# Tokens to and from the experts through two DRAM buffers, in a two-layer transformer trunk

### What does this kernel compute?

```python
def moe_swiglu(x, router, w1, w3, w2):
    logits = (x @ router).astype(jnp.float32)
    top_val, top_idx = lax.top_k(logits, TOP_K)          # TOP_K = 2
    wts = jax.nn.softmax(top_val, axis=-1)
    comb = jnp.sum(jax.nn.one_hot(top_idx, N_EXPERTS, dtype=jnp.float32) * wts[..., None], axis=-2).astype(x.dtype)
    y = jnp.zeros_like(x)
    for e in range(N_EXPERTS):
        y = y + comb[..., e:e + 1] * swiglu(x, w1[e], w3[e], w2[e])
    return y

def trunk_layer(x, cvec, lp, layer, ctx):
    mod = (jax.nn.silu(cvec) @ lp['ada_w'] + lp['ada_b']).reshape(*cvec.shape[:-1], 1, 6, D_MODEL)
    sh1, sc1, g1, sh2, sc2, g2 = (mod[..., i, :] for i in range(6))
    y, new_ctx = mixer(rms_norm(x, lp['norm1_g']) * (1 + sc1) + sh1, lp, layer, ctx)
    x = x + g1 * y
    h = rms_norm(x, lp['norm2_g']) * (1 + sc2) + sh2
    if layer % 2 == 0:
        f = swiglu(h, lp['ffn_w1'], lp['ffn_w3'], lp['ffn_w2'])
    else:
        f = moe_swiglu(h, lp['moe_router'], lp['moe_w1'], lp['moe_w3'], lp['moe_w2'])
    return x + g2 * f, new_ctx
```

### Which lines change?

Two DRAM buffers hold one row per place in a job. GpSimd computes the two rows of every token and writes its features there once, by four indirect DMAs; each job but the first loads its 128 rows with one DMA and turns them by eight fp32 transposes. A job's result is stored as rows. After the store of the last job but one, GpSimd gathers the two result rows of each token, weighs, gates and adds them to `x`; only the last job is scattered by a product with `pickT`. Job 0 still gathers by product, now in fp32 and in one part. Both buffers are zeroed in layer 0, behind its second norm. The gate rows of the feed-forward part are built before the norm instead of behind it, the tokens are transposed before the position sums, and GpSimd makes the softmax weights. The output leaves in four halves by SyncE's queue. In layer 0 VectorE makes the first residual before it splits tiles of the feed-forward block.

```diff
             def load_expert(job, expert):
...
+                    if j == 3:
+                        load_rows_of(job)
+                    if j == 4:
+                        store_rows_before(job)
...
+            def load_rows_of(job):
+                sp.wait_ge(S["scattered"], 64)
+                sp.wait_ge(S["xg_psum"], job + 1)
+                sp.dma_start(xg_tok[:], xrows[bass.ds(job * P + P, P), :]).then_inc(S["xg_in"], 16)
+
+            def store_rows_before(job):
+                sp.wait_ge(S["ye_ready"], job * 2 + 2)
+                sp.dma_start(yrows[bass.ds(job * P, P), :], ye_sb[:]).then_inc(S["y_rows"], 16)
...
+            for i in range(2 * G):
+                half, g = i // G, i % G
+                y = (OUT["y_prompt"], OUT["y_sample"])[g]
+                sp.wait_ge(S["y_half"], i + 1)
+                sp.dma_start(y[0][:, 512 * half:512 * half + 512], x[:, g, 512 * half:512 * half + 512]).then_inc(
+                    S["y_stored"], 16)
```

GpSimd:

```diff
+                if l == 0:
+                    for i in range(JOBS + 1):
+                        pool.dma_start(xrows[P * i:P * i + P, :], T["tables"][:, C_ZERO:C_ALL]).then_inc(
+                            S["x_zeroed"], 16)
+                    for i in range(JOBS + 1):
+                        pool.dma_start(yrows[P * i:P * i + P, :], T["tables"][:, C_ZERO:C_ALL]).then_inc(
+                            S["y_zeroed"], 16)
...
+            for c in range(2):
+                for g in range(G):
+                    pool.indirect_dma_start(xrows, row_of(c, g), h_tok[:, g, :], None).then_inc(S["scattered"], 16)
...
+            n_jobs = pool.value_load(job_int[0:1, 0:1], min_val=NE, max_val=JOBS)
+            pool.wait_ge(S["y_rows"], n_jobs * 16 + 16)
...
+            for c in range(2):
+                for g in range(G):
+                    pool.indirect_dma_start(y_tok[:, c, g, :], None, yrows[0:(JOBS + 1) * P, :], row_of(c, g),
+                                            element_offset=P * D).then_inc(
+                        S["y_got"], 16)
+            pool.wait_ge(S["y_got"], 64)
+            pool.wait_ge(S["gb_sb"], 8)
+            for g in range(G):
+                for c in range(2):
+                    chain(pool.tensor_scalar(y_tok[:, c, g, :], y_tok[:, c, g, :], w[:, g, c:c + 1], None, ALU.mult))
+                chain(pool.tensor_tensor(y_tok[:, 0, g, :], y_tok[:, 0, g, :], y_tok[:, 1, g, :], ALU.add))
+                chain(pool.tensor_tensor(y_tok[:, 0, g, :], y_tok[:, 0, g, :], gbc[:, g, :], ALU.mult))
+                pool.tensor_tensor(x[:, g, :], x[:, g, :], y_tok[:, 0, g, :], ALU.add).then_inc(S["x2_ready"], 1)
```

ScalarE and VectorE, at the start of a job and behind the last:

```diff
+                        esplit(t0e + 1)
+                        act.wait_ge(S["xg_psum"], e + 1)
+                        act.copy(xg_hi[:], B[:, 2:4, :].rearrange("p b (k t) -> p (b k) t", t=P)).then_inc(
+                            S["xg_hi_ready"], 1)
                         esplit(t0e + HI)
-
                         act.wait_ge(S["tile_used"], e * N_EXP + t0e)
-                        act.copy(ye_hi[:], X[:, 2:4, :].rearrange("p b n -> p (b n)")).then_inc(S["ye_hi_ready"], 1)
+                        act.wait_ge(S["y_rows"], e * 16 + 16)
+                        act.copy(ye_sb[:, 0:512], X[:, 2, :]).then_inc(S["ye_ready"], 1)
...
-                            if j == 0:
-                                accumulate(e)
-                            if j == 3:
-                                dve.wait_ge(S["pickT_psum"], e + 1)
-                                pick_job(e + 1)
...
-                        gathered_lo(e * 2 + 3)
                         esplit(t0e + N_EXP)
-                    output_lo(n_jobs)
-                    accumulate(n_jobs)
-                    dve.wait_ge(S["ys_used"], n_jobs * 2 + 4)
-                    residual(1)
+                    dve.wait_ge(S["x2_ready"], 2)
+                    for i in range(2 * G):
+                        half, g = i // G, i % G
+                        cs = slice(512 * half, 512 * half + 512)
+                        out = (silu_e, hid_e)[half][:, g, :]
+                        dve.wait_ge(S["ys_psum"], i + 1)
+                        chain(dve.scalar_tensor_tensor(out, B[:, 2 * g + half, :], rtmp[:, g, 294:295], gbc[:, g, cs],
+                                                       ALU.mult, ALU.mult))
+                        dve.tensor_tensor(x[:, g, cs], x[:, g, cs], out, ALU.add).then_inc(S["y_half"], 1)
```

TensorE:

```diff
                 pe.wait_ge(S["gb_sb"], 4 * l + 2)
+                gate_rows(1)
+                pe.wait_ge(S["gb_sb"], 4 * l + 4)
                 norm_T(4 * l + 2)
...
-                    pe.wait_ge(S["pick_ready"], 2)
-                    pe.wait_ge(S["h_tok_lo"], 2)
-                    gather(0)
-                    gather(1)
+                    pe.wait_ge(S["h_tok_ready"], 2)
+                    pe.wait_ge(S["pick_ready"], 2)
+                    for k in range(KT):
+                        for g in range(G):
+                            ins = pe.matmul(B[:, 2 + k // 4, (k % 4) * P:(k % 4 + 1) * P], h_tok[:, g, k * P:(k + 1) * P],
+                                            pick[:, g, :], start=(g == 0), stop=(g == G - 1))
+                    ins.then_inc(S["xg_psum"], 1)
...
-                            if j == 0:
-                                scatter(e)
-                            if j == 1:
-                                for g in range(G):
-                                    ins = pe.transpose(X[:, 2, g * P:(g + 1) * P], pick[:, g, :].bitcast(F32), ident)
-                                ins.then_inc(S["pickT_psum"], 1)
-                        pe.wait_ge(S["pickT_sb"], e + 1)
+                        pe.wait_ge(S["ye_ready"], e * 2 + 2)
                         for i in range(N_EXP_DN):
...
                             if i == 4:
-                                pe.wait_ge(S["pick_ready"], e * 2 + 4)
-                                gather(0)
-                            if i == 6:
-                                gather(1)
+                                pe.wait_ge(S["xg_in"], e * 16 + 16)
+                                for k in range(KT):
+                                    ins = pe.transpose(B[:, 2 + k // 4, (k % 4) * P:(k % 4 + 1) * P],
+                                                       xg_tok[:, k * P:(k + 1) * P], ident)
+                                ins.then_inc(S["xg_psum"], 1)
...
-                    scatter(n_jobs)
```

More of the change, by code:

```diff
@@ L572, in load_expert @@
                     tt += 1
+            sp.wait_ge(S["y_zeroed"], 16 * (JOBS + 1))
+            sp.dma_start(yrows[(JOBS + 1) * P:(JOBS + 1) * P + 1, :], T["tables"][0:1, C_ZERO:C_ALL]).then_inc(
+                S["y_rows"], 16)
             with sp.Fori(0, NE) as e:
@@ L695, in _ @@
                     load_b_weights(1)
+                else:
+                    pool.wait_ge(S["a_on"], 4)
+                    pool.dma_start(router[:], T["moe_router"][0].rearrange("(k p) e -> p k e", p=P)).then_inc(
+                        S["router_in"], 16)
+                    pool.dma_start(etab[:], T["tables"][:, C_IOTA:C_ZERO]).then_inc(S["router_in"], 16)
                 pool.wait_ge(S["kv_stored"], 32 * (l + 1))
@@ new lines, in _ @@
+            pc, tri = rtmp[:, :, 56:64], tab[:, C_TRI:C_TRI + 64].rearrange("p (e j) -> p e j", j=8)
+            orank, n_all = rtmp[:, 0, 104:112], rtmp[:, 1, 105:106]
+            dd, ot, row_e = rtmp[:, 0, 112:120], rtmp[:, :, 272:280], rtmp[:, :, 280:288]
+            chosen = rtmp[:, :, 16:32].rearrange("p g (c e) -> p g c e", e=8)
+            each = rtmp[:, :, 256:272].rearrange("p g (c e) -> p g c e", e=8)
+            rows = rtmp[:, :, 288:290]
+            four = [P, G, 2, 8]
+            pool.wait_ge(S["jobs_ready"], 1)
@@ new lines, in _ @@
+            chain(pool.tensor_tensor(row_e, row_e, pc, ALU.add))
+            chain(pool.tensor_tensor(row_e, row_e, ot, ALU.add))
+            chain(pool.tensor_tensor(each, chosen, row_e.unsqueeze(2).broadcast_to(four), ALU.mult))
+            chain(pool.tensor_tensor(each[:, :, :, 0:4], each[:, :, :, 0:4], each[:, :, :, 4:8], ALU.add))
+            chain(pool.tensor_tensor(each[:, :, :, 0:2], each[:, :, :, 0:2], each[:, :, :, 2:4], ALU.add))
+            chain(pool.tensor_tensor(rows.unsqueeze(3), each[:, :, :, 0:1], each[:, :, :, 1:2], ALU.add))
@@ new lines, in _ @@
+            ex, w = rtmp[:, :, 80:81], rtmp[:, :, 82:84]
+            base, late, comb_last, pos_last = (rtmp[:, 1, 116:117], rtmp[:, :, 290:292], rtmp[:, :, 294:295],
+                                               rtmp[:, :, 295:296])
+            part, w_last = rtmp[:, :, 292:294], rtmp[:, :, 296:298]
+            pool.wait_ge(S["r_exp"], 1)
+            chain(pool.tensor_scalar(w[:, :, 0:1], ex, 1.0, None, ALU.add))
+            for g in range(G):
+                chain(pool.tensor_tensor(w[:, g, 0:1], w[:, g, 0:1], neg_half[:, 0:1], ALU.pow))
@@ new lines, in _ @@
```

(70 more changed lines are left out.)

177 lines of the change are left out of this document (77 added, 100 removed).

### What did one profiled run look like?

How to read it: one execution, slowest core, us unless ns; L and a number is a source line. 1 busy time by engine, 2 the same in 40 slices (tenths; PEclk the granted TensorE clock), 3 DMA queues, 4 the chain that set the end, 5 groups by cost and what they waited for, 6 DMA issues and landing times.

```text
span 1931.4 us, 22643 instructions
## 1 busy us (share of the span) xinstructions
PE 1798.8 (93%) x8484; PEld 1428.4 (74%) x8484; DVE 1367.8 (71%) x1081; ACT 1106.7 (57%) x1033; POOL 146.8 (8%) x177
## 2 busy tenths in 40 slices
PE   5989988799989898687999999999999999999996
PEld 2867756688877667466888888888888888888885
DVE  1775655555458645545888888888888888888885
ACT  2545443443344354424777777777677776777773
POOL 2430102000007110100000000000000000000000
PEclk7999998899999999985999999999999999999998
DMA  9656576455545565630999999999999999999993
GB/s 332 220 187 237 199 284 208 131 180 190 171 129 196 174 212 191 229 131 28 348 351 349 363 342 355 360 342 358 339 358 363 349 351 349 348 359 345 353 361 126
DMA packets 227718, 521.25 MB, mean 270 GB/s; under 512 B 8836, under 2 KB 15480, under 8 KB 227664
## 3 DMA queue, kind: packets, MB, share of 16 engines
q1 hardware_dynamic: 224640, 513.65, 75.7%
q0 software_dynamic: 2672, 6.72, 1.1%
q10 hardware_dynamic: 352, 0.15, 0.0%
HBM read 518.22 MB, written 2.26 MB: 269 GB/s over the span
## 4 chain that ended last, share of the span: by engine, by line
PE 81%; DVE 11%; ACT 3%; DMA 2%; issue 2%; POOL 1%; SPq 0%; DVEq 0%; ACTq 0%
PE B L1724 19%; PE B L1725 18%; PE B L1726 18%; PE X L1724 5%; PE X L1726 5%; PE X L1725 5%; DVE lo L1155 3%; DVE conv L1312 2%; PE B L2116 2%; PE B L1788 1%; PE X L2159 1%; DMA raw<-in_w_in 1%; DVE yacc L1657 1%; ACT hi L726 1%; DMA raw<-in_ada_w 1%
## 5 line engine op out<-in xcount | busy, mean ns | idle before, releaser
L1155 DVE TENSOR_TENSOR lo<-raw,hi 128x2048 fp32r<-128x2048 f32 (+2 forms) x443 | 1001.4, 2278 | 242.8 <-ACT hi L726 240.3
L726 ACT CAST hi<-raw 128x2048 fp32r<-128x2048 f32 (+2 forms) x443 | 841.3, 1904 | 426.3 <-PE B L1726 322.2
L1724 PE MATMUL B<-hi,xg_hi 128*128 128x512 f32 x896 | 359.1, 401 | 7.4 <-DVE lo L1155 6.6
L1725 PE MATMUL B<-lo,xg_hi 128*128 128x512 f32 x896 | 350.2, 391 | 0.0
L1726 PE MATMUL B<-hi,xg_lo 128*128 128x512 f32 x896 | 350.2, 391 | 0.0
L1724 PE MATMUL B<-hi,hT_hi 128*128 128x512 f32 (+2 forms) x704 | 275.4, 391 | 14.0 <-DVE lo L1155 9.2
L1725 PE MATMUL B<-lo,hT_hi 128*128 128x512 f32 (+2 forms) x704 | 269.4, 383 | 0.0
L1726 PE MATMUL B<-hi,hT_lo 128*128 128x512 f32 (+2 forms) x704 | 269.0, 382 | 0.0
L1724 PEld LDWEIGHTS B<-hi,xg_hi 128*128 128x128 f32 x896 | 168.6, 188 | 55.1 <-DVE lo L1155 22.2
L1726 PEld LDWEIGHTS B<-hi,xg_lo 128*128 128x128 f32 x896 | 168.4, 188 | 36.7
L1725 PEld LDWEIGHTS B<-lo,xg_hi 128*128 128x128 f32 x896 | 168.8, 188 | 32.7
(11 more groups left out here) (318 smaller groups left out, 1609.2 us busy)
## 6 DMA issues: line engine op xcount, KB each, us to landing
raw<-in_moe_w SPq DMA_DIRECT2D x336, 1024.0 KB, 5.1
raw<-in_ada_w SPq DMA_DIRECT2D x48, 1024.0 KB, 6.1
raw<-in_w_in SPq DMA_DIRECT2D x48, 1024.0 KB, 5.1
raw<-in_ffn_w SPq DMA_DIRECT2D x33, 1024.0 KB, 5.1
raw<-in_w_out SPq DMA_DIRECT2D x8, 1024.0 KB, 5.1
raw<-in_a_w_o SPq DMA_DIRECT2D x4, 1024.0 KB, 12.0
raw<-in_w_in SPq DMA_DIRECT2D x4, 832.0 KB, 9.2
raw<-in_w_in SPq DMA_DIRECT2D x4, 512.0 KB, 12.2
```

What stands on the lines that cost most here:

```text
L726: act.copy(hi[:, h, 0:n], raw[:, s, 0:n]).then_inc(S["hi_ready"], 1)
L1155: dve.tensor_tensor(lo[:, s, 0:n], raw[:, s, 0:n], hi[:, h, 0:n].bitcast(F32), ALU.subtract).then_inc(S["lo_ready"], 1)
L1724: pe.matmul(out, s_hi, w_hi, start=start, stop=False)
L1725: pe.matmul(out, s_hi, w_lo, start=False, stop=False)
```

### How long did it take before?

| | |
|---|---|
| median of the runs | 1937.08 us |
| the profiled execution | 1933.3 us, span 1931.4 us |
| TensorE busy | 1798.8 us, 93% |
| VectorE, ScalarE, GpSimd busy | 71%, 57%, 8% |
| DMA, mean over the span | 270 GB/s, 521.25 MB |
| expert jobs | 8, of 42 tiles of 1 MB each |
| first weight product of the experts | at 908.33 us |
| last weight product | begins at 1911.09 us |

### What happened to the run time?

Run time went down by 2.2%.

The changed kernel takes 1896.23 us, the median of 4 runs (1891.69 to 1899.18), against 1937.0 us before. The ratio is 0.978 with a 95% interval of 0.9762 to 0.9798, so it is 41 us faster. The prediction was 1879 us with a range of 1863 to 1899 us: the direction was right, the time lies inside at the upper end, and about 70% of the forecast gain came.

The account below looks back on a forecast made before the run. The prediction took TensorE to set the pace in the expert loop, with the weight stream just fitting at 376 GB/s. Sum: 1937 - 42 - 11 - 4 - 4 + 3 = 1879 us, range 1863 to 1899 us (8 in 10).

Parts of the forecast that it names:

- TensorE sets the pace of a job: Expert loop: TensorE busy 9.9 to 10.0 of every 10 us at full clock, one job following another after 125.2 us.
- The rival: Row transfers queue ahead of weight tiles, nearly full DMA queues hold jobs to 127 us; about 1943 us; chance of slower 0.04.
- 5.2 us less a job, 42 us over eight: Expert loop: gathers, scatter products, pick transposes and two VectorE accumulations go, eight fp32 transposes (1.0 us) come.
- 3 us for late tiles and for GpSimd in the last job: Experts: loss of 3 us allowed for late weight tiles and for GpSimd disturbing VectorE in the last job.
- 11 us in front of the experts: Before experts: gate rows (3.8 us), job tables, token split (2.35 us) leave the path, one gather replaces two; transposes cost 1.5.
- 4 us in the tail: Kernel end: GpSimd does combining, gating and adding mostly ahead, and four half-size pieces overlap their stores; 4 us gained.
- 4 us in front of the dense block, where the memory has room for the zeroing: Before dense feed-forward: residual no longer waits for two splits, net 4 us; buffer zeroing falls where memory has room.

### Why the prediction had the direction right and the gain too large

The kernel became 41 us faster, 1937.0 to 1896.2 us, because three stretches that TensorE or a serial chain had filled became shorter: in the traces the experts by 17.1 us, the stage in front of them by 14.1 us and the tail by 9.5 us. The experts would have gained 29 us, had not 12 us gone again in the last job, 9 of them to GpSimd's arithmetic on the returned rows. (The traced executions differ by 34 us of span. The rest up to 41 us is put down to spread between executions: stretches with the same code took 8 us more in the changed one.)

**TensorE sets the pace of a job.** This was right in the main. With most gather and scatter products left out of the kernel before and nothing else changed, it took 1909.1 us, 29 us less, and a job 122.0 instead of 125.2 us. The rival, that row transfers and weight stream would hold a job to 127 us, was wrong: with the row transfers cut to one row a job stayed at 121.3 us, and the stream ran at 369 GB/s in the changed kernel and faster in stretches of 10 us.

**5.2 us less a job, 42 us over eight.** This is the term that was mis-sized. An ordinary job went from 125.2 to 121.3 us, 3.9 us. The larger part of what is missing is a wait that the change itself built: the two copies of a job's tokens now stand at the start of the job, in line with the splits of its first tile, and TensorE waits 0.8 us for them. With the copies put back into the job before, a job took 120.5 us, 4.7 us under the old one. The last 0.5 us is open; of the forecast 5.2 us only 4.5 had prices, and 0.7 us for the turning of the pick matrices and VectorE's accumulations had none. Also, the sum multiplied by eight where only seven steps between jobs have the gain in full: job 0, which starts the row transfers, took 96.5 us up to the turning of the next tokens, as against 95.9 us. With the rows cut to one it took 95.1 us, so they cost 1.4 us there (one run). The granted clock costs about as much: it stayed at its lower level (0.5) for 5.7 us behind the first expert product, before for 2.7 us. At 0.43 us from product to product instead of 0.23 that is 1.4 us more, an estimate from the two traces.

**3 us for late tiles and for GpSimd in the last job.** This step failed by size: the last job lost 12 us (133.2 us where its neighbours took 121.3). GpSimd spends 42 us weighing, gating and adding, and while it does VectorE's splits, which read two operands from SBUF, take up to 4.5 us instead of 2.29 us; TensorE waits for them. The slow ones stand beside GpSimd's instructions with two tensor operands: two splits took 8.29 us beside those, 4.80 us beside the weighing, which has one. With this arithmetic left out the kernel took 1881.3 us, a ratio to the kernel before of 0.9706 instead of 0.978, or 14 us, and the step 124.2 us; the trace shows 9 of these 14 us. The remaining 3 us of the step fall beside the four gathers of rows, where a weight tile took 11.2 us to arrive and TensorE was idle for 2.6 us; that the gathers cause it is likely and not tested. The prediction had named this mechanism, but gave it and late tiles together only 3 us, without pricing the arithmetic or the splits beside it. The Trainium skill, in "VectorE: DVE Perf Modes", section "Two Vector instructions with no wait between them", says that the second SBUF read interface of VectorE is shared with GpSimd; the trace fits, since VectorE's product `hid_e`, with one operand in PSUM, kept 0.67 us in the same microseconds. The Trainium skill's "GPSIMD Engine Reference", section 4.1, puts GpSimd at about half VectorE's speed for two-input operations; here 128x1024 instructions with two tensor operands took 2.59 to 4.33 us on GpSimd and 1.23 us on VectorE, 2.1 to 3.5 times as long. The shortest agrees with the page; all of GpSimd's ran beside VectorE's splits, and no run shows them alone.

**11 us in front of the experts.** It was 14.1 us, and part of that is luck. The stretch up to the router's products lost 2.7 us, that from the router to the gather 4.5 us, and the gather 0.9 us: the named terms (gate rows, no split of the tokens and no job tables ahead of the gather, one gather for two) gave 8.1 of their 11 us. Two things that the forecast did not have gave 5.9 us. One is the clock: the router's 32 products took 4.61 us at a granted clock of 0.80, a mixture of both levels, and 7.00 us at 0.50 (the lower level, 1.2 GHz) before. With the gate rows put back behind the norm, right ahead of the router, they took 7.00 us at 0.50 again and the stage 42.0 instead of 37.5 us; part came back further on, where the clock rose earlier. The other is the order of the first split: ScalarE and VectorE now split the first weight tile before they copy the gathered tokens, and from the end of the gather to the first expert product it took 3.1 us instead of 6.6. With the copies put ahead of that split again, the wait in front of the first expert product was 6.64 us as in the kernel before, against 3.11 us. The 5.4 us from the router's products to the end of the gather are read from the traces; no run took the tables, the split or the gather back.

**4 us in the tail**, from the end of the last weight product to the end of the span. It was 9.5 us (19.9 to 10.4 us). Up to the issue of the last store it went from 12.2 to 8.0 us, 4.2 us, as much as was forecast for all of it. The step that was mis-sized is the store behind it, 7.7 to 2.4 us. It was counted as overlapped pieces, but the larger part is who issues it: with the same four pieces issued by GpSimd the tail was 17.1 us instead of 10.4. The last store ended the span 8.9 us after its issue by GpSimd and 2.4 us by SyncE. The Trainium skill's "Advanced Engine Details and Errata", section "DGE: Hardware vs Software", gives about 1 us to the first byte for the one and 0.6 us for the other. That is a smaller thing than the time to the end of the program, where the difference here is 6.5 us. It includes whatever closes GpSimd's queue at the end of the program, which no run separated.

**4 us in front of the dense block, where the memory has room for the zeroing.** Together it was 1.5 us in the trace. The residual no longer waits for two splits, and the stretch up to the first dense product took 18.2 instead of 21.5 us: 3.3 of the 4 us. The zeroing was put at nothing; the dense block took 1.9 us more. Twelve transfers to each buffer, 12.6 MB written and as much read, filled the DMA queues for some 50 us; tiles of 1 MB landed after 20.3 us instead of 5.1 us, and TensorE waited 2.5 us once. With half of them left out the tiles landed after 6.2 us and the block was 2.8 us shorter. Four other executions had the whole zeroing and tiles as late: TensorE waited 2.0 to 2.3 us in two and not at all in the other two, whose block was as short as with half of the zeroing (186.3 and 186.4 us against 186.2). So its price was 0 to 2.5 us, by execution. An average of 173 GB/s before (368 to 560 us) said nothing of a burst.

**The sum.** The forecast had the experts at -39 us, the rest at -19 us; the traces show -17 and -25 us, and the stretches with unchanged code took 8 us more in the execution that was profiled. The two misses partly cancelled.

### What carries over to other kernels?

Work that is moved to an idle GpSimd is priced by what it does to VectorE's two-operand instructions while it runs: put it where VectorE has slack, or leave it on the engine whose time is known. When a product is taken off the limiting engine, look at what stood behind it: the copies that replace it may come to lie right in front of the next product, as here for 0.8 us a job. In front of the first job the opposite order pays: splitting the first tile before copying the tokens saved 3.5 us. Issue the last store of a program by SyncE's queue and not by GpSimd's, and look at how late other transfers land beside a burst of bulk transfers even where the mean load is low. When a stretch changes by 2 or 3 us between two traces, compare it in every trace at hand: here the same code differed by as much.

### What did the runs show of the hardware?

- VectorE's 128x2048 subtraction with both operands in SBUF took 2.29 us alone and up to 4.50 us beside GpSimd arithmetic with two tensor operands; an instruction with one operand in PSUM was not slowed (0.67 to 0.68 us).
- The core's DMA carried 369 to 375 GB/s over 100 us with weight tiles arriving in time, and 387 to 399 GB/s over 5 to 10 us beside the gathers of rows, where tiles came late.
- A last store of 256 KB ended the span 8.9 us after its issue by GpSimd and 2.4 us after its issue by SyncE.
- Clearing two DRAM buffers by 24 transfers of 512 KB raised the landing of 1 MB weight tiles from 5.1 us to between 17.3 and 20.3 us (6.2 us with half of them left out); TensorE waited for them 2.0 to 2.5 us in three of five executions.
- With eight gate products moved to stand right ahead of the router, its 32 products ran at a granted clock of 0.50 instead of 0.80.
- The same mixer code, 300 us long, ran 6 us longer in one profiled execution than in another, at a granted clock of 0.92 and 0.96; four runs of the changed kernel spread over 7.5 us, four of the kernel before over 2.2 us, and seven of the kernel before on another chip over 10.8 us.
